# Turning the residual by products with diagonals of the tokens' roots

**Profile.** How to read it: one execution, slowest core, us unless ns; L and a number is a source line. 1 busy time by engine, 2 the same in 40 slices (tenths; PEclk the granted TensorE clock), 3 DMA queues, 4 the chain that set the end, 5 groups by cost and what they waited for, 6 DMA issues and landing times.

```text
span 1870.9 us, 30648 instructions
## 1 busy us (share of the span) xinstructions
PE 1737.1 (93%) x11458; PEld 1582.0 (85%) x11458; DVE 1308.8 (70%) x2051; ACT 880.8 (47%) x1190; POOL 257.6 (14%) x266
## 2 busy tenths in 40 slices
PE   6996899979899998999999989999899989989998
PEld 6955899969688997876899979997799979869997
DVE  5665776769769676666677765346777769967766
ACT  5465544452354544456544453434554452065453
POOL 0000990000045000000000014000593000000000
PEclk9988899989899999999999999999999999999999
DMA  6323445423075553330355445531354533125453
GB/s 260 112 80 124 159 169 200 182 110 103 33 196 191 198 188 147 109 143 33 146 189 193 164 153 183 187 125 49 154 202 187 194 114 144 59 93 200 168 191 112
DMA packets 41101, 277.97 MB, mean 149 GB/s; under 512 B 4928, under 2 KB 5056, under 8 KB 8768
## 3 DMA queue, kind: packets, MB, share of 16 engines
q1 hardware_dynamic: 38560, 270.61, 39.4%
q0 software_dynamic: 2464, 6.29, 1.4%
HBM read 275.84 MB, written 1.05 MB: 148 GB/s over the span
## 4 chain that ended last, share of the span: by engine, by line
PE 79%; DVE 15%; ACT 3%; issue 1%; DMA 1%; SPq 0%; DVEq 0%; ACTq 0%
PE bank L1233 15%; PE bank L1232 15%; PE bank L1231 15%; PE bank L1317 7%; PE bank L1318 7%; PE bank L1319 7%; DVE arena L1072 6%; DVE w_lo L740 3%; PE bank L1225 2%; PE bank L1357 2%; PE bank L1286 2%; PE bank L1338 2%; PE bank L1271 1%; PE bank L1273 1%; PE bank L1272 1%
## 5 line engine op out<-in xcount | busy, mean ns | idle before, releaser
L1231 PE MATMUL bank<-h_hi,w_hi 128*128 128x256 f32 x2552 | 728.0, 285 | 2.4 <-DVE w_lo L740 2.3
L1232 PE MATMUL bank<-h_hi,w_lo 128*128 128x256 f32 x2552 | 722.7, 283 | 0.0
L1233 PE MATMUL bank<-h_lo,w_hi 128*128 128x256 f32 x2552 | 722.7, 283 | 0.0
L1231 PEld LDWEIGHTS bank<-h_hi,w_hi 128*128 128x128 f32 x2552 | 490.8, 192 | 6.7 <-DVE arena L1019 2.7
L1232 PEld LDWEIGHTS bank<-h_hi,w_lo 128*128 128x128 f32 x2552 | 490.5, 192 | 3.6 <-issue 1.7
L1233 PEld LDWEIGHTS bank<-h_lo,w_hi 128*128 128x128 f32 x2552 | 490.2, 192 | 0.0
L938 DVE TENSOR_TENSOR w_lo<-raw,w_hi 128x2048 fp32r<-128x2048 f32 x145 | 331.8, 2314 | 2.9 <-ACT w_hi L544 2.1
L740 DVE TENSOR_TENSOR w_lo<-raw,w_hi 128x2048 fp32r<-128x2048 f32 (+2 forms) x116 | 249.2, 2164 | 114.3 <-ACT w_hi L412 113.6
L544 ACT ACTIVATE w_hi<-raw 128x2048 fp32r<-128x2048 f32 x150 | 287.0, 1914 | 86.2 <-PE bank L1319 85.2
L1317 PE MATMUL bank<-w_hi,h_hi 128*128 128x512 f32 x632 | 253.3, 401 | 32.9 <-DVE h_lo L932 12.0
L532 ACT ACTIVATE arena<-bank,par 128x256 f32<-128x256 f32 x220 | 112.3, 561 | 338.3 <-PE bank L1233 224.0
(11 more groups left out here) (128 smaller groups left out, 1643.3 us busy)
## 6 DMA issues: line engine op xcount, KB each, us to landing
raw<-wstream SPq DMA_DIRECT2D x251, 1024.0 KB, 4.8
arena<-rpb POOLq DMA_DIRECT2D x32, 96.0 KB, 3.4
arena<-dilated_bias POOLq DMA_DIRECT2D x8, 256.0 KB, 3.2
raw<-wstream SPq DMA_DIRECT2D x4, 384.0 KB, 3.2
raw<-wstream SPq DMA_DIRECT2D x6, 256.0 KB, 3.1
cst<-consts SPq DMA_DIRECT2D x1, 1120.0 KB, 12.6
x<-x_in SPq DMA_DIRECT2D x1, 1024.0 KB, 5.1
sq<-gains POOLq DMA_DIRECT2D x2, 512.0 KB, 3.6
```

Of the source, the lines that this page charges most:

```text
L1231: nc.tensor.matmul(dst, w_parts[0], x_parts[0], start=start, stop=False, **kw)
L1232: nc.tensor.matmul(dst, w_parts[1], x_parts[0], start=False, stop=False, **kw)
L1233: return nc.tensor.matmul(dst, w_parts[0], x_parts[1], start=False, stop=stop, **kw)
```

**Timings so far.**

- time, median of 3 runs: 1876.19 us (1874.01 to 1881.97)
- profiled execution, its own time: 1872.72 us
- profiled execution, its span: 1870.9 us
- TensorE matmul busy: 1737.1 us (93%)
- TensorE weight load busy: 1582.0 us (85%)
- VectorE busy: 1308.8 us (70%)
- ScalarE busy: 880.8 us (47%)
- GpSimd busy: 257.6 us (14%)
- chain that ended last, by engine: PE 79%, DVE 15%, ACT 3%

**Task.**

```python
def rmsnorm(x, g):
    xf = x.astype(jnp.float32)
    y = xf * lax.rsqrt(jnp.mean(xf * xf, axis=-1, keepdims=True) + EPS)
    return y.astype(x.dtype) * g

...
    h = _rmsnorm(x, norm_mix_pre[l])
    proj = h @ w_in[l]
...
        h = rmsnorm(x, norm2_g[i])
        x = x + conv_ffn(h, ffn_w_up[i], ffn_dw_w[i], ffn_dw_b[i], ffn_w_down[i]).astype(x.dtype)
```

**Modification.** VectorE no longer writes the scaled copy. It multiplies the identity by each half's column of roots and puts the two diagonals of 128x128 into `hn`. TensorE waits for both and then forms each block as a plain f32 matmul: the tile of `x` is the stationary operand, the diagonal the moving one. What follows (`turned`, the evictions) is as before.

```diff
-                for q in (0, 2, 1, 3):
-                    nc.vector.tensor_scalar(xs_piece(q), x_piece(q), tok_y[:, q // 2:q // 2 + 1], None, ALU.mult)\
-                             .then_inc(x_scaled, 1)
+                for j in range(2):
+                    nc.vector.tensor_scalar(hn[:, 0, j * P:(j + 1) * P], cc("ident", P), tok_y[:, j:j + 1], None, ALU.mult)\
+                             .then_inc(root_diag, 1)
...
             def prenorm():
 
-                for n in range(2):
-                    k["scaled"] += 2
-                    pe.wait_ge(x_scaled, k["scaled"])
-                    for t in range(4 * n, 4 * n + 4):
-                        for j in range(2):
-                            at = (t % 2) * S + j * P
-                            last = nc.tensor.transpose(bank[DOWN0 + t // 2][:, at:at + P], xs[:, j, t * P:(t + 1) * P], ident)
-                        if t % 2:
-                            last.then_inc(turned, 1)
+
+                k["diag_r"] += 2
+                pe.wait_ge(root_diag, k["diag_r"])
+                for t in range(8):
+                    for j in range(2):
+                        at = (t % 2) * S + j * P
+                        last = nc.tensor.matmul(bank[DOWN0 + t // 2][:, at:at + P], x[:, j, t * P:(t + 1) * P],
+                                                hn[:, 0, j * P:(j + 1) * P], start=True, stop=True)
+                    if t % 2:
+                        last.then_inc(turned, 1)
```

More of the change, by code:

```diff
@@ L189, in build_program @@
         gain_loaded = sem("gain_loaded")
-        piece_sq, v_ready, x_scaled, turned = sem("piece_sq"), sem("v_ready"), sem("x_scaled"), sem("turned")
+        piece_sq, v_ready, root_diag, turned = sem("piece_sq"), sem("v_ready"), sem("root_diag"), sem("turned")
         sq_done, sum_done, stat_read = sem("sq_done"), sem("sum_done"), sem("stat_read")
```

**Estimate beforehand.** The prediction took the serial chain opening each of ten stages, through TensorE, as the bound. Added work of 1.75 us less a 0.4 us earlier start gave +1.3 us a stage, +13 us in all: 1889 us, range 1881 to 1897.

**After the run.** The kernel now needs 0.64% more time.

| | before | after |
|---|---|---|
| time, median | 1875.97 us (1873.20 to 1881.97, 6 runs) | 1889.44 us (1883.67 to 1889.98, 6 runs) |
| ratio to before, 95% interval | | 1.0064 (1.0045 to 1.0083) |
| profiled execution, time and span | 1872.72, 1870.9 us | 1889.35, 1887.5 us |
| TensorE matmul busy, records | 1737.1 us, 11458 | 1755.4 us, 11618 |
| VectorE busy | 1308.8 us | 1296.0 us |

The account below looks back on a forecast made before the run.

Parts of the forecast that it names:

- serial chain: Opening of each of ten stages: VectorE scales, TensorE turns, first stage product follows on TensorE; nothing overtakes this chain.
- The earlier start: Stage opening: two diagonals, some 0.5 us, replace two scalings, 0.90 us, so TensorE starts about 0.4 us earlier.
- The cost of the products: Turning on TensorE: plain f32 products leave two records, transposes one; sixteen more records at full clock, 1.75 us a stage.
- the 0.11 us that was estimated: Turning on TensorE: estimated time of one 128-column record at full clock, with 0.22 us for a product.
- the claim that the price is the same wherever the clock rises: Turning: products run at half clock first, then full; wherever it rises, additional work is worth sixteen full-clock records, 1.75 us.
- What followed the turning: Behind the turning: h_hi, h_lo and the split of the next chunk still finish ahead of TensorE.
- The sum: Whole kernel: 1.75 - 0.4 = +1.3 us a stage, +13 us for ten, giving 1889 us.
- The way to the other side: Turning: diagonal products as cheap as transposes, both hidden behind weight loads; only ten times 0.4 us remains, 1872 us.

**Why the prediction was right.**

The forecast was 1889 us (1881 to 1897); 1889.44 us was measured.

**The main cause.** A plain f32 product of this size occupies TensorE for two records where a transpose occupies it for one. The busy time of the turning rose from 34.2 us (160 records) to 55.0 us (320 records), 20.8 us over the ten stages. It stands in a serial chain that opens each stage (the tokens' roots on VectorE, the turning, the first product of the stage), and where the chain was followed nothing hides it. With the old scaled copy and its waits kept and only the transposes replaced by plain products with the identity, the kernel took 1896.25 us, 20.3 us more than before; with the new diagonals and waits kept and only the products replaced by transposes (of the unscaled residual, so that the scaling itself is left out), it took 1873.60 us, 2.4 us less than before. So the form of the turning carries the whole loss, and the rest of the change is a small gain: 2.4 us with transposes, and 6.8 us with products (1896.25 to 1889.44 us).

**The earlier start.** Expected were 0.5 us for both diagonals and a start 0.4 us earlier in each stage. In the attention stage two diagonals took 0.49 us in the chain, where the two scalings that TensorE had waited for took 0.90 us, and TensorE's idle time ahead of the turning fell from 68.4 to 64.4 us, 0.40 us a stage. VectorE got rid of 12.7 us of busy time for the scaling (17.8 to 5.1), of which two thirds were worth nothing: the other two scalings had run behind the first transposes.

**The cost of the products.** The prediction took 1.75 us a stage, sixteen records at the full clock. The two profiled executions show 2.08 us ((55.0 - 34.2) / 10), so the term fell short by a sixth of what they measured. By the times, the form is worth 2.0 us a stage with the old waits (1896.25 against 1876.0) and 1.6 us with the new ones (1889.44 against 1873.60), so that 1.75 lies between. The traces show two parts of the difference. A record costs a little more than the 0.11 us that was estimated: making each product twice added 320 records at 0.117 us each, which is 1.87 us for sixteen. And the claim that the price is the same wherever the clock rises holds for the turning alone only if the half clock lasts equally long in both kernels. In the nine openings behind the first, the turning ran at half clock for about 28 us before and about 32 us after. A stage product takes 0.21 us at half clock (attention stage, before) and 0.12 us at the full one, so these 4 us are worth nearly 2 us, by estimate. Most of that had only moved: counted over the 14 us from the start of each turning, products of the stage included, the half clock lasted about 31 us before and 32 us after. Single stages differ more: the turning took 5.20 us in the retention stage and 6.29 us in the fourth feed-forward stage, where the clock stayed at half for longer.

**What followed the turning.** The prediction said that the steps behind the turning, the eviction of its result in two parts (`h_hi` on ScalarE, `h_lo` on VectorE) and the split of the next weights, would still be done ahead of TensorE. They were: in the attention stage the turning began at 742.78 us, took 5.42 us, and the first product of the stage came at 748.19 us with no wait between, though VectorE's idle time for `h_hi` ahead of `h_lo` grew from 11.4 to 38.1 us over the kernel.

**The sum.** In the profiled executions it is 20.8 - 4.0 = 16.8 us, and their spans differ by 16.6 us. That near agreement hides two smaller terms: TensorE's whole busy time rose by 18.3 us only, and its whole idle time fell by 1.7 us. When each product was made twice, the turning's busy time grew by another 37.3 us and the time by 36.3 us, which shows the path from the opening to the end to be a direct one.

The medians differ by 13.5 us, and the forecast was 13; that these two are so close is in part luck. Run for run the time goes with the mean granted clock: the kernel before took 1872.72 to 1873.59 us in five runs at 0.968, 1876.0 us, its median, in a run at 0.966, and 1880.84 and 1881.47 us at 0.963. The kernel after took 1889.57 us at 0.968. At that clock the two are some 16 us apart, as in the profiled executions: the products cost more than was forecast, and the median of before belongs to a lower clock.

**The way to the other side.** The prediction's strongest alternative, products as cheap as transposes with only the earlier start left, had been put at 1872 us. The kernel with transposes behind the diagonals is that case, at 1873.60 us; for plain products it did not come about. Its reason had been that the weight loads hide the rest; the loads doubled with the products (160 to 320 records), and which of the two sets the pace of a product isn't shown. The Trainium skill, "Perfetto Trace Analysis", section "Transposes", asks that a logical transpose use the transpose and not a standard matmul; the 20.3 us of the run with the old waits agree.

**What to carry to other kernels.**

Folding a scaling into a transpose, as a product with a diagonal, turns a one-record f32 transpose into a two-record f32 product; before taking it for free, count the records of an f32 product that the profile already holds. What VectorE saves counts only up to the operation that releases TensorE: here 0.40 us of a stage's start, against some 1.8 us of additional work on the engine that the stage waits for. Where a program has both a gain and a loss in one edit, the two missing corners (each part alone) price them apart.

**What the runs showed of the hardware.**

The clock rose while TensorE did nothing but transposes. In the kernel before, at the opening of the retention stage, windows with all engines' busy times (PEclk, the granted clock, third from the end) and the chain of waits read:

```profile
1103.20:1104.00 0.80, 0.80 (x5) 0.80 (x4) 0.78 (x2) 0.80 (x2) 0.00 (x0) 0.50 0.00 0
1104.00:1104.70 0.70, 0.70 (x7) 0.70 (x6) 0.70 (x3) 0.69 (x3) 0.00 (x0) 0.67 0.00 0
```

```profile
1101.19 3.54 PE bank L1225 x16
1104.73 0.12 PE bank L1231
```

The granted clock goes from 0.50 (1.2 GHz) to a mean of 0.67 between 1104.00 and 1104.70 us, and the first product follows the transposes at 1104.73 us in the chain, at 0.12 us from the first on. Records overlap, so this is close: the clock rose at about 1104.46 us by that mean, and the record of the first product begins at 1104.49 us. The margin is wider in the fifth feed-forward stage, where the turning begins at 1671.72 us behind 4.55 us of idle time: the clock rises at about 1674.49 us, and the record of the first product begins at 1674.77 us:

```profile
1671.72:1674.30 2.58, 2.58 (x12) 2.58 (x13) 1.29 (x4) 1.41 (x4) 0.00 (x0) 0.50 0.00 0
1674.30:1674.70 0.40, 0.40 (x5) 0.40 (x4) 0.40 (x2) 0.39 (x2) 0.00 (x0) 0.76 0.00 0
```

The Trainium skill, "TensorE: Matmul & The Clock Gate", section "Part 4: PE-mode transpose", says beside its times of a bf16 transpose that the full clock doesn't engage for transposes; these rows differ from it, and the measurement decides for these f32 transposes.

The stretches at half clock inside the stages do not stay where they were. At the end of the first feed-forward stage the last products begin behind 2.04 us of idle time in both kernels, at 379.93 us before and at 385.35 us after. The kernel before and then the kernel after show:

```profile
380.00:383.00 3.00, 3.00 (x9) 2.38 (x10) 2.07 (x1) 0.69 (x2) 0.00 (x0) 0.64 0.00 0
383.00:386.00 3.00, 3.00 (x12) 2.38 (x12) 0.00 (x0) 0.74 (x3) 0.00 (x0) 0.79 0.86 311
```

```profile
384.00:387.00 3.00, 1.65 (x7) 1.39 (x8) 2.93 (x5) 0.00 (x0) 0.00 (x0) 1.00 0.00 0
387.00:390.00 3.00, 3.00 (x15) 2.47 (x14) 0.49 (x1) 1.60 (x5) 0.00 (x0) 1.00 0.48 98
```

Among these products the clock fell to half before the change and did not after. From one opening to the next, single stages differ between the two profiled executions by -0.25 us (the first feed-forward stage: 205.31 to 205.06 us between the starts of VectorE's operations) to +3.97 us (the first mixer: 176.68 to 180.65 us). One stage of one execution says little, then, of a change of 1.3 us a stage; the ten openings together say more.
